# Seven-product multiplication over two column blocks at once, in a two-layer transformer step

### What is the reference?

```python
z = rmsnorm(h, norm_ffn_g)
ff = (silu(z @ w_ffn_gate) * (z @ w_ffn_up)) @ w_ffn_down      # 2048 -> 5632 -> 2048
...
x = x + square(relu(hm @ w_up_2)) @ w_down_2                   # 2048 -> 8192 -> 2048
```

### Which lines change?

The seven products now go over two neighbouring column blocks at once: the two halves of the 2 by 2 scheme are whole blocks of 512 columns (gate and up, or two hidden blocks). Three of the eight pairs are still made that way, in a loop body of 16 tiles, ten plain ones and three pairs of two. A pair's raw tiles lie in a buffer of their own (`s_raw`, single), the sums too (`b_sum`, before double), and the shared products stand in four whole PSUM banks. The hidden blocks are transposed in another place of the loop. The second tile of a pair is split in one of its two chunks only.

```diff
-ORDER = (0, 4, 5, 1, 6, 2, 3, 7)
-SEVEN = (3, 5, 6)
-HALF = COLS // 2
+PLAN = "001S010S11S01"
+SEVENS = 3
...
+                            free = max([k - RING] + [x + 1 for x in SEVEN_AT if x < k and PAIRS[k][2] is not None and x + 1 != k])
+                            tile(k % RING, i + free + 1 + r * 16, src, 2, 512, raw(k, k % RING)[0])
...
             def b_sums(m0, q, i, r):
-                pool.wait_ge(w_landed[slot], 16 * (i // RING + 1) + r * (16 * 16 // RING))
-                pool.wait_ge(b_lo_split, m + 1 + r * (2 * PAIRS))
-                pool.tensor_tensor(d[:, 0:2], w[:, 1::2], w[:, 0:2], ALU.subtract).then_inc(pool_step, 1)
-                pool.tensor_tensor(d[:, 2], d[:, 1], w[:, 0], ALU.add).then_inc(pool_step, 1)
-                pool.tensor_tensor(d[:, 3], w[:, 2], d[:, 2], ALU.subtract).then_inc(b_summed, 1)
+                B = lambda c, b: s_raw[:, b, c, :]
+                for k in (i, i + 1):
+                    pool.wait_ge(w_landed[k % RING], 16 * (k // RING + 1) + r * (16 * 16 // RING))
+                pool.wait_ge(b_lo_split, 2 * (m0 + q) + 2 + r * (2 * SEVENS))
+                pool.tensor_tensor(b_sum[:, 1], B(1, 1), B(0, 1), ALU.subtract).then_inc(pool_step, 1)
+                pool.tensor_tensor(b_sum[:, 0], B(0, 1), B(0, 0), ALU.subtract).then_inc(b_summed, 1)
+                pool.tensor_tensor(b_sum[:, 2], b_sum[:, 1], B(0, 0), ALU.add).then_inc(pool_step, 1)
+                pool.tensor_tensor(b_sum[:, 3], B(1, 0), b_sum[:, 2], ALU.subtract).then_inc(b_summed, 1)
...
             # TensorE, one pair; each product() is three matmuls of 512 columns
+                pe.wait_ge(lo_split, i + 1 + r * 16)
+                product(acc[B % 2][0][:], x(0, 1), w(1, 0))
+                product(flat(psS), x(0, 0), w(0, 0), first).then_inc(tile_done, 1)
+                pe.wait_ge(lo_split, i + 2 + r * 16)
+                product(acc[(B + 1) % 2][0][:], a(2), w(1, 1)).then_inc(tile_done, 1)
+                pe.wait_ge(b_lo_split, 2 * m + 3 + r * (2 * SEVENS))
+                product(flat(psO), a(0), s(0), first)
+                pe.wait_ge(b_lo_split, 2 * m + 4 + r * (2 * SEVENS))
+                product(acc[B % 2][1][:], x(1, 1), s(3))
+                product(bank[0][:], a(3), s(1), first)
+                product(bank[1][:], a(1), s(2), first).then_inc(seven_done, 1)
...
             # VectorE, in the loop, for each of the 16 positions k
+                            if k + LEAD in [x + 1 for x in SEVEN_AT]:
+                                dve.wait_ge(b_summed, 2 * (m0 + SEVEN_AT.index(k + LEAD - 1)) + 2 + r * (2 * SEVENS))
+                            loop_lead(T + k + LEAD, k + LEAD, r)
```

At the beginning, x comes first in a piece of 256 columns, TensorE multiplies a cleared tile ten times before and between the first transposes, and the first tile's products with `w_hi` start before `w_lo` is there:

```diff
+    S += [("warm", 0), ("gain_T",), T("0a", 0), ("lead",), ("warm", 1), T("0a", 1), ("lead",), part(0, 0), part(0, 1)]
+    S += [T("0b", 0), T("0b", 1), ("lead",), part(1, 0), T(1, 0), part(1, 1), T(1, 1), ("lead",)]
```

In the cross attention the memory's gain is multiplied by GpSimd before the transposes (`gain_mem`), the values are made in two blocks of 256 columns, and the attention's steps and the first tiles of its output product are put in between:

```diff
-    S += weave(block_steps("w_v_cross_2", 0, DC, 0, 512, "memT", 0, "ckv", 1),
-               [[("T", "cqq", 0)], [("T", "cqq", 1)], [("scores", g)], [("scores", g + 1)], ...
+    values = [s for c0 in (0, 256) for s in block_steps("w_v_cross_2", 0, DC, c0, 256, "memT", 0, "ckv", 512 + c0)]
+    S += weave(values, [[("T", "cqq", 0)], [("T", "cqq", 1)], [("scores", g)], [], [("scores", g + 1)], ...
+    S += [("tile", o[0], 0), ("output", g + 2), ("output", g + 3), ("part", early, 0, 0), ("T", "co1", 0), ...
```

More of the change, by code:

```diff
@@ L73, with pair_tiles @@
 D_FF1, D_FF2 = 5632, 8192
-ORDER = (0, 4, 5, 1, 6, 2, 3, 7)
-SEVEN = (3, 5, 6)
-PAIRS = len(SEVEN)
-HALF = COLS // 2
+PLAN = "001S010S11S01"
+SEVENS = 3
+def pair_tiles():
+    k, s, out = [0, 0], 0, []
+    plain = (0, 4, 5, 6, 7)
+    for x in PLAN:
+        if x == "S":
+            s += 1
+            out += [(0, s, 0), (1, s, 1)]
+        else:
+            b = int(x)
+            out.append((b, plain[k[b]], None))
+            k[b] += 1
+    return out
+PAIRS = pair_tiles()
+SEVEN_AT = [i for i, x in enumerate(PAIRS) if x[2] == 0]
+FIRST_AT, LAST_AT = ([[i for i, x in enumerate(PAIRS) if x[0] == b and x[2] is None][j] for b in range(2)] for j in (0, -1))
 IN1_GLOW = 3 * COLS + 4 * COLS
@@ L163 @@
 xp("cqq", "cqo", 0, 128, 4, "cqT", 0, "dve")
-for name, src, i0 in (("hid0", "hb0", 0), ("glu6", "hb0", 20), ("glu5", "hb0", 16), ("relu6", "hb1", 20),
-                      ("relu4", "hb1", 12)):
+for name, src, i0 in (("glu6", "hb0", 20), ("glu5", "hb0", 16), ("relu5", "hb0", 16), ("relu6", "hb1", 20),
+                      ("relu3", "hb0", 8), ("relu4", "hb1", 12)):
     xp(name, src, 0, 128, 4, "hT", i0, "split")
-xp("co", "cqo", 0, 128, 4, "coT", 0, "split")
+for j in range(2):
+    xp(f"co{j}", "cqo", 256 * j, 128, 2, "coT", 2 * j, "split")
 def attention_groups():
@@ L176, in attention_groups @@
                 groups.append((kind, t, h, SEQ if t or kind == "C" else P))
-    return groups
+    return groups[:-4] + [groups[i] for i in (-4, -2, -3, -1)]
 GROUPS = attention_groups()
@@ L309, in schedule, with down @@
     S += sums_[:3] + both("merged3") + sums_[3:]
-    def down(w, k0, last):
-        blocks = [block_steps(w, k0, 24, 512 * j, 512, "hT", 0, "add", 512 * j, () if j else hidden_needs(last, 6)) for j in range(4)]
-        return weave(blocks[0], [[], both(last)], 1) + [s for b in blocks[1:] for s in b]
+    def down(w, k0, *last):
+        needs = (None,) * (6 - len(last)) + last
+        blocks = [block_steps(w, k0, 24, 512 * j, 512, "hT", 0, "add", 512 * j, () if j else needs) for j in range(4)]
+        return weave(blocks[0], [[]] + [both(x) for x in last], 1) + [s for b in blocks[1:] for s in b]
     gate = lambda j, needs=(): ("w_ffn_gate", 0, DC, 512 * j, 512, "xT", 0, "silu", 0, needs)
@@ L372, in schedule @@
[L372 to L375, removed]
+    values = [s for c0 in (0, 256) for s in block_steps("w_v_cross_2", 0, DC, c0, 256, "memT", 0, "ckv", 512 + c0)]
+    S += weave(values, [[("T", "cqq", 0)], [("T", "cqq", 1)], [("scores", g)], [], [("scores", g + 1)], [("probs_T", g)], [("scores", g + 2)],
+                        [("probs_T", g + 1)], [("scores", g + 3)], [("probs_T", g + 2), ("output", g)], [("output", g + 1)],
+                        [("probs_T", g + 3)], [("T", "co0", 0)], [("T", "co0", 1)]], 1)
@@ new lines, in schedule @@
+    o = [make_block("w_o_cross_2", 0, 4, 512 * j, 512, "coT", 0, "add", 512 * j, {0: "co0", 1: "co1"}) for j in range(4)]
+    early = dict(o[1], ahead=1)
+    S += [("tile", o[0], 0), ("output", g + 2), ("output", g + 3), ("part", early, 0, 0), ("T", "co1", 0), ("part", early, 0, 1), ("lead",)]
+    S += [("T", "co1", 1), ("tile", o[0], 1), ("evac", o[0], (0, 1))] + pieces_of_norm(6, 0)
+    S += [("tile", o[1], 1), ("evac", o[1], (0, 1))] + pieces_of_norm(6, 1)
+    S += into_norm(6, [None, None] + o[2:], {(2, 0): 0, (3, 0): 1, (3, 1): 2})
@@ L409, in number @@
     out, shapes, wrote, seen = [], {}, {}, {}
-    c = dict(tile=0, lead=0, block=0, unit=0, split=0, hidden=0, seven=0, relus=0, silus=0, sums=0, squares=0, root=0, gained=0)
+    c = dict(tile=0, lead=0, block=0, unit=0, split=0, hidden=0, seven=0, pairs=0, relus=0, silus=0, sums=0, squares=0, root=0, gained=0)
     ahead = 0
@@ L417, in number @@
             b, k = s[1], s[2]
-            name = b["needs"][CK * k // 4] if b["needs"] and k % 2 == 0 else None
+            if isinstance(b["needs"], dict):
+                name = b["needs"].get(k)
+            else:
+                name = b["needs"][CK * k // 4] if b["needs"] and k % 2 == 0 else None
             ts = (0, 1) if kind == "tile" else (s[3],)
@@ L487, in number @@
             c["hidden"] += 4 * n if per == 4 else 0
-            c["seven"] += 2 * n * PAIRS
+            c["seven"] += SEVENS * n
+            c["pairs"] += n
             c["relus"] += 4 * n if per == 4 else 0
@@ L653, in build @@
         mem_in = [sem(f"mem_in{j}") for j in range(4)]
-        gain_rows_in = {"x": sem("gain_rows_x_in"), "mem": sem("gain_rows_mem_in")}
-        x_in, x_again_in = [[sem(f"x{t}_in{j}") for j in range(4)] for t in range(NT)], sem("x_again_in")
+        gain_rows_in = sem("gain_rows_in")
+        gain_mem_in, mem_gained = sem("gain_mem_in"), sem("mem_gained")
+        x0a_in, x0b_in = [sem(f"x0a_in{t}") for t in range(NT)], sem("x0b_in")
+        x_in, x_again_in = [None] + [sem(f"x_in{j}") for j in range(1, 4)], sem("x_again_in")
+        still_cleared = sem("still_cleared")
         gain_in = [None] + [sem(f"gain_in{i}") for i in range(1, 8)]
@@ L705, in block_read, with x_landed @@
             eng.wait_ge(acc_free[b % 2][t], b // 2 + 1)
+        def x_landed(eng, j, t):
+            if j == 0:
+                eng.wait_ge(x0a_in[t], 16)
+                eng.wait_ge(x0b_in, 16)
+            else:
+                eng.wait_ge(x_in[j], 16)
         def units_read(eng, n):
@@ L818, in turned, with loop_of, halves_of, raw @@
             return v[:, :, ::-1] if name[:2] in ("aq", "ya") else v
+        def loop_of(s):
```

(137 more changed lines are left out.)

355 lines of the change are left out of this document (163 added, 192 removed).

### What does the profiler show before the change?

One profiled execution on the slowest core, in us unless ns is written; L12 is line 12 of the kernel. 1 busy time (PEld: TensorE's weight loads), 2 busy tenths in 40 slices (PEclk: granted clock), 3 DMA queues, 4 the chain that ended last, 5 costly groups with the idle time before them and its releaser, 6 DMA issues.

```text
span 2563.4 us, 34477 instructions
## 1 busy us (share of the span) xinstructions
PE 2538.8 (99%) x12762; PEld 2169.3 (85%) x12762; DVE 1650.6 (64%) x1843; ACT 1286.1 (50%) x1729; POOL 556.1 (22%) x442
## 2 busy tenths in 40 slices
PE   8999999999999999999999999999999999999998
PEld 6889888888888888888889988888788888888887
DVE  5556454655899844699656766565578546854574
ACT  5445444444555533555455554455556434643453
POOL 1001100112466400456102301011245001500120
PEclk9999999999999999999999999999999999999999
DMA  7645556576666666656656645465366566666664
GB/s 242 202 140 163 165 173 191 188 237 183 192 183 189 205 196 191 188 188 195 233 177 185 187 141 164 140 206 197 123 190 196 190 196 176 194 199 195 179 216 156
DMA packets 248610, 477.24 MB, mean 186 GB/s; under 512 B 15057, under 2 KB 33681, under 8 KB 247457
## 3 DMA queue, kind: packets, MB, share of 16 engines
q1 hardware_dynamic: 246304, 464.40, 58.6%
q0 software_dynamic: 2112, 11.08, 1.2%
q10 hardware_dynamic: 64, 0.02, 0.0%
HBM read 473.32 MB, written 2.12 MB: 185 GB/s over the span
## 4 chain that ended last, share of the span: by engine, by line
PE 83%; POOL 8%; DVE 3%; DMA 3%; issue 2%; ACT 1%; POOLq 0%; ACTq 0%; SPq 0%; DVEq 0%
PE acc L1340 73%; POOL b_sum L940 3%; PE unit L1386 3%; POOL b_sum L942 3%; DVE w_lo L1638 2%; POOL b_sum L944 2%; PE acc L1375 2%; DMA w_raw<-in_w_ffn_gate 1%; DMA w_raw<-in_w_ffn_up 1%; PE psS L1375 1%; PE psO L1375 1%; PE psO L1525 1%; ACT w_hi L1094 1%; DVE b_sum_lo L1667 1%; PE psS L1447 0%
## 5 line engine op out<-in xcount | busy, mean ns | idle before, releaser
L1638 DVE TENSOR_TENSOR w_lo<-w_raw,w_hi 128x1024 fp32r<-128x1024 f32 (+5 forms) x892 | 1129.7, 1276 | 774.7 <-ACT w_hi L1094 721.3
L1094 ACT ACTIVATE w_hi<-w_raw 128x1024 fp32r<-128x1024 f32 (+5 forms) x892 | 917.3, 1038 | 752.2 <-PE acc L1340 709.3
L1340 PE MATMUL acc<-w_hi,xT_hi 128*128 128x512 f32 (+4 forms) x2096 | 815.5, 389 | 2.5 <-DVE w_lo L1638 2.5
L1340 PE MATMUL acc<-w_hi,xT_lo 128*128 128x512 f32 (+4 forms) x2096 | 803.3, 383 | 0.0
L1340 PE MATMUL acc<-w_lo,xT_hi 128*128 128x512 f32 (+4 forms) x2096 | 803.1, 383 | 0.0
L1340 PEld LDWEIGHTS acc<-w_hi,xT_hi 128*128 128x128 f32 x2096 | 394.8, 188 | 72.6 <-issue 5.2
L1340 PEld LDWEIGHTS acc<-w_lo,xT_hi 128*128 128x128 f32 x2096 | 394.2, 188 | 73.2
L1340 PEld LDWEIGHTS acc<-w_hi,xT_lo 128*128 128x128 f32 x2096 | 395.0, 188 | 66.9 <-issue 0.5
L1340 PE MATMUL acc<-w_hi,hT_hi 128*128 128x512 f32 x864 | 337.4, 391 | 0.0
L1340 PE MATMUL acc<-w_lo,hT_hi 128*128 128x512 f32 x864 | 336.5, 390 | 0.0
L1340 PE MATMUL acc<-w_hi,hT_lo 128*128 128x512 f32 x864 | 336.5, 389 | 0.0
(11 more groups left out here) (370 smaller groups left out, 2548.6 us busy)
## 6 DMA issues: line engine op xcount, KB each, us to landing
w_raw<-in_w_in SPq DMA_DIRECT2D x168, 512.0 KB, 3.6
w_raw<-in_w_up SPq DMA_DIRECT2D x128, 512.0 KB, 4.0
w_raw<-in_w_down SPq DMA_DIRECT2D x128, 512.0 KB, 4.1
w_raw<-in_w_ffn_gate SPq DMA_DIRECT2D x88, 512.0 KB, 4.0
w_raw<-in_w_ffn_up SPq DMA_DIRECT2D x88, 512.0 KB, 4.0
w_raw<-in_w_ffn_down SPq DMA_DIRECT2D x88, 512.0 KB, 4.1
w_raw<-in_w_out SPq DMA_DIRECT2D x64, 512.0 KB, 4.1
w_raw<-in_w_in SPq DMA_DIRECT2D x24, 368.0 KB, 3.3
```

What stands on the lines that cost most here:

```text
L1094: act.activation(w_hi[:, slot, 0:kc, 0:n], w_raw[:, slot, 0:kc, 0:n], ACT.Copy).then_inc(hi_split, 1)
L1340: ins = pe.matmul(ac[t][:, 0:n], a[:, l0 + c, t * P:(t + 1) * P], w[:, slot, c, 0:n], start=start and c == 0 and m == 0, stop=stop and c = ...
L1638: dve.tensor_tensor(w_lo[:, slot, 0:kc, 0:n], w_raw[:, slot, 0:kc, 0:n], w_hi[:, slot, 0:kc, 0:n].bitcast(F32), ALU.subtract).then_inc(lo_ ...
```

### What were the times without the change?

| | before |
|---|---|
| time, median of 3 runs | 2564.63 us (2563.33 to 2565.48) |
| time of the profiled execution | 2565.22 us |
| its span | 2563.4 us |
| TensorE busy | 2538.8 us (99%) |
| VectorE busy | 1650.6 us (64%) |
| ScalarE busy | 1286.1 us (50%) |
| GpSimd busy | 556.1 us (22%) |
| mean HBM traffic | 186 GB/s |

### Faster or slower?

The kernel now needs 0.57% more time.

The changed kernel takes 2578.5 us (2577.4 to 2582.5) against 2564.7 us before: a ratio of 1.0057, 95% interval 1.004 to 1.0075. That is 14 us slower; the forecast was 2551 us. The profiled execution of the changed kernel has a span of 2577.1 us.

The account below looks back on a forecast made before the run. TensorE was taken to set the loops' time, with VectorE close behind. Savings of 11 + 3 + 3 = 17 us took 2564.6 to 2547.6; with 3 us for new waits the forecast was 2551 us, range 2541 to 2584.

Parts of the forecast that it names:

- 126 products of 256 columns become 63 of 512, worth 11 us: In the loops: 0.27 us saved a pair, three pairs in fourteen iterations, 11 us less on the path.
- TensorE's iteration of 42.40 us becomes 41.6: In the loops: TensorE, busy 42.14 of 42.40 us an iteration before, then needs 41.6.
- 3 us from the beginning: At the start: smaller first pieces and high-half-first products give back about 3 us of TensorE's 3.1 us wait for x.
- 3 us from the cross attention: In the last attention: values in two halves give back about 3 us of TensorE's 2.8 us wait.
- 3 us left for new small waits: Whole kernel: an allowance of 3 us added to 2547.6 us, giving 2551.
- The forecast's own rival: In the loops: serial sums, single buffer and waiting load stall TensorE 2.5 us an iteration, 2583 us; slower given 0.28.
- The helpers matter as soon as they come late: In the loops: TensorE sets the time, but VectorE is close behind with 39.03 us busy, so late helpers matter.

Follow-up runs that it names:

- short sums: The changed kernel with the four GpSimd sums of a pair made for 64 of their 512 columns, all else kept; 2547.2 us, ratio 0.9938.

### Why was the prediction wrong?

The cause of the 14 us: TensorE waits in the loops for the split sums of a pair. A pair's load, its four GpSimd sums and the splits behind them follow one another, the next pair's load waits for the sums and the next sums for the splits, and that line is longer than TensorE's time between two pairs: 15.2 us from the second to the third pair of an iteration, where TensorE needs 12.9. With the sums cut to 64 columns the kernel took 2547.2 us, 31 us less than the changed kernel, and no pair waited; with all the work kept and only the starts of loads and sums moved forward it took 2560.0 us, 18 us less.

- *126 products of 256 columns become 63 of 512, worth 11 us.* Right. A pair without a wait takes 4.76 us where two pairs of half width took 2 x 2.52 = 5.04 us before; 42 times 0.28 is 11.8 us. It is there in the changed kernel and covered by the waits.
- *TensorE's iteration of 42.40 us becomes 41.6.* The window of 42.40 us was taken for an iteration, which it was not: from transpose to transpose the old loop takes 1120.72 - 1077.42 = 43.3 us, and the new one without waits 42.4 (with short sums, 1099.59 - 1057.22). The saving per iteration was right, the level 0.8 us too low. In the relu loop the saving was smaller, 44.2 to 43.9 us.
- *3 us from the beginning.* It kept 1.3: the first product starts at 7.69 us in place of 10.14, but the next tiles wait for the splits of x (1.8 us for `xT_lo`).
- *3 us from the cross attention.* Right: 109.5 to 106.7 us.
- *3 us left for new small waits.* This is the step that failed. The loops' stage went from 925.3 to 940.9 us, and with the sums cut to 64 columns to 908.9: 32 us that hang on the sums, 23.4 of them waits inside the pairs and 3.9 waits ahead of the transposes. The forecast's own rival had the line, its parts (four sums in series, a single buffer, a load that waits) and, at 2.5 us of stall an iteration, 2583 us; the parts it summed, 14 us a pair and 42 to 45 us an iteration against 41.6, stood above TensorE's time in all of their range. They were put in the rival's sentence and not in the sum. In the trace the iteration is 44.9 us. The rival had the loss nearly right, 35 us against 32, but as three equal chains in an iteration; in the trace the loss falls on the third pair, 17.5 of the 23.4 us, which stands nearest to the pair before it. (The operation of 1.30 us that the rival's sum took as made alone ran beside a split of VectorE; the figure holds all the same: sums beside an idle VectorE took 1.28 to 1.30 us in the changed kernel.)
- *The helpers matter as soon as they come late.* Right, but VectorE's 39.03 busy us of 42.40 pointed at the wrong measure. In the changed kernel VectorE is busy 32.8 us of 44.9 and GpSimd 17.7, both less than before, and the loop is slower. What counted was the length of the line, not the load of any engine: one more sum a pair added 58.5 us of GpSimd work and 58 us to the kernel, some 8 of them (an estimate) by a lower granted clock.
- *Not priced at all:* in each of three down products stand 16 transposes in place of 8, so the down products take 3.0 us more (603.0 to 606.0). The loops' stage lost the same 24 transposes, so this shifts time and costs none that the runs show.

How far the trouble was new: the old kernel with one more 256-column sum a pair lost 52 us as well. Its six shorter lines of three sums just fitted; three lines of four long sums, in one buffer, did not, although they are 32% less work (256.9 in place of 376.3 us). When only the third pair's load was taken out of the line, by putting its tiles into idle ring slots, 6 us came back: the waits inside the pairs fell from 23.4 to 11.0 us, the rest of the wait moved to the next single buffer, the one of the sums, and 4.4 us more went in TensorE's waits for finished hidden blocks.

A sum of 512 columns takes 1.29 us while VectorE stands still and up to 2.3 us beside its splits, which read two tensors; with the starts of loads and sums moved forward the sums took 300.1 us in all, against 256.9. The Trainium skill's page SBUF — State Buffer, in its section "Who interferes with whom", says that a VectorE instruction with two inputs in SBUF contends with a GpSimd instruction that reads SBUF, as an exclusive lock on a shared port pair. These times agree with it, although some sums beside splits stay at 1.3 us. That the longer sums ate part of what earlier starts gave is likely but was not tried by itself.

What stays open: 13 us lie between the kernel with earlier starts (2560.0 us) and the one with sums of 64 columns (2547.2). 6.8 of them are seen as waits of pairs and 3.2 as waits for finished hidden blocks; how the rest divides between the sums' length and what VectorE loses beside them was not tried. Nor was a second buffer for the raw tiles or the sums, nor a plan in which the three pairs stand evenly.

### What carries over to other kernels?

When one engine's work becomes fewer and larger pieces, add up the line from load to use, piece by piece, with each buffer that the next piece has to wait for, and set it against the main engine's time from one use to the next; a low busy share says nothing about it. If that line comes out longer over most of its range, its excess belongs in the sum and not in a remark on risk. Measure that time at the place where two uses stand closest. Making one step of the helper twice is a cheap test of whether it has any slack, if the granted clock is read beside it.

### What did the runs show of the hardware that was not expected?

- Products of 512 columns that each load new weights start 0.2267 us apart, those of 256 columns 0.120 us, at a granted clock of 1.00 (2.4 GHz): one of 512 costs 0.013 us less than two of 256. The Trainium skill's page TensorE: Matmul & The Clock Gate, section "Wait — 56ns, not 53.3ns?", gives N / 2.4 GHz and about 2.5 ns for back-to-back products, which would be 0.216 and 0.109 us; both are 0.011 us longer here, and the measurement decides.
- GpSimd's operation on two tensors takes 0.32 us for 64 columns, 0.74 for 256 and 1.29 for 512 when VectorE stands still; beside VectorE one of 64 columns took up to 1.40 us.
- The clock fell in some of the waits: with one more sum a pair in the changed kernel the granted clock was 0.5 (1.2 GHz) in nine places in the loops, eight of them inside third pairs that took 8.7 to 10.1 us for 4.76 us of products; with sums of 64 columns, where no pair waits, it was 1.00 (2.4 GHz) throughout the loops. It stayed at 1.00 in the loops of the kernel before with one more sum a pair too, where two neighbouring pairs waited 2.1 us at most.
